# Experts in a sorted order, in pairs of one with 96 slots and one with 64

## The edit

- Expert 0 keeps the first place. The other seven are sorted on the chip by their token counts (`load` is 8 times the count plus the index, then `max` and `max_index`); the three fullest go to the even places, which have 96 slots, the other four to the odd places, which have 64.
- Ranks and combine weights are moved to the new order by a one-hot product (`in_places`).
- The number of rounds follows from expert 0 and the 1st sorted count against 96, and the 4th against 64.
- A 64-slot expert takes two sets of four matmuls for each k tile in place of three. Its slots are doubled to 128 partitions, so that its results lie in two halves.
- The DRAM layout of the weights is by expert; the address of each load is computed from a register that holds the expert of the place. The loop over the first three pairs in SyncE's program is unrolled.

```diff
-CAP = 96
-GRP = CAP // 32
+CAPS = (96, 64)
+SLOT0 = (0, CAPS[0])
+SLOTS = sum(CAPS)
+GRP = CAPS[0] // 32
+HALF = 2
...
+def moe_chunk_of(u):
+
+    kind, e, j = moe_phase(u)
+    return 4 * ("gate", "up", "down").index(kind) + j
...
-            def load_moe(c, u):
+            def load_moe(expert, u):
 
                 w = moe_width(u % PAIR_CHUNKS)
                 j = u % MOE_SLOTS
-                sp.dma_start(moe_slot(j)[:, 0:w], moe_in[c][:, 0:w]).then_inc(moe_full[j], 16)
+                sp.dma_start(moe_slot(j)[:, 0:w], moe_in[expert * 12 + moe_chunk_of(u % PAIR_CHUNKS)][:, 0:w])\
+                    .then_inc(moe_full[j], 16)
...
-                load_moe(u, u)
+                load_moe(0, u)
             sp.wait_ge(route, 1)
             rounds = sp.value_load(cnt_i[0:1, 0:1], min_val=1, max_val=3)
+            experts = [0] + [sp.value_load(place_i[0:1, i:i + 1], min_val=1, max_val=E - 1) for i in range(1, E)]
             with sp.Fori(0, rounds) as r:
-                with sp.Fori(0, 3) as p:
-                    for u in range(MOE_SLOTS, MOE_SLOTS + PAIR_CHUNKS):
-                        sp.wait_ge(moe_used, r * 96 + p * 24 + (u - MOE_SLOTS + 1))
-                        load_moe(p * PAIR_CHUNKS + u, u)
-                for u in range(72 + MOE_SLOTS, 96 + MOE_SLOTS):
+                for u in range(MOE_SLOTS, 96 + MOE_SLOTS):
                     sp.wait_ge(moe_used, r * 96 + (u - MOE_SLOTS + 1))
-                    load_moe(u % 96, u)
+                    c = u % 96
+                    load_moe(experts[2 * (c // PAIR_CHUNKS) + moe_phase(c % PAIR_CHUNKS)[1]], u)
...
+                            for a in range(HALF):
+                                act.activation(sgm[:, a], ps[:, a, 0:UPW], ACT.Silu,
+                                               scale=slot_vs[:, p % 2, 1, 1:2]).then_inc(m_silu, 1)
...
+            chain(dve.scalar_tensor_tensor(out=load[:, 1:E], in0=ps[:, 3, 1:E], scalar=float(E), in1=iot[:, 1:E],
+                                           op0=ALU.mult, op1=ALU.add))
+            chain(dve.scalar_tensor_tensor(out=rk_e[:], in0=ps[:, 2, 0:3 * E].rearrange("p (i e) -> p i e", i=3),
                                            scalar=1.0, in1=msk[:], op0=ALU.add, op1=ALU.mult))
             chain.wait()
+            chain(dve.max(loads[:], load[:]))
+            chain.wait()
+            chain(dve.max_index(place_u[:], loads[:], load[:]))
+            chain.wait()
+            chain(dve.tensor_copy(place[:, 1:4, 0], place_u[:, 0:3]))
+            chain(dve.tensor_copy(place[:, :, 1], place_u[:, 3:7]))
+            chain.wait()
+            placed = place[:].rearrange("p a e -> p (a e)")
+            chain(dve.tensor_tensor(moved[:], placed.unsqueeze(2).to_broadcast([128, E, E]),
+                                    iot[:, 0:E].unsqueeze(1).to_broadcast([128, E, E]), ALU.is_equal))
+            chain.wait()
+
+            def in_places(dst, src):
+
+                chain(dve.tensor_tensor(moves[:], src.unsqueeze(2).to_broadcast([128, 3, E, E]),
+                                        moved[:].unsqueeze(1).to_broadcast([128, 3, E, E]), ALU.mult))
+                chain.wait()
+                chain(dve.tensor_reduce(dst, moves[:], AX.X, ALU.add))
+                chain.wait()
+
+            in_places(rk[:, :, 3], rk_e[:])
...
+                for e in range(2):
+                    chain(dve.tensor_scalar(rk[:, :, r, e:E:2], rk[:, :, 3, e:E:2], -1.0 - CAPS[e] * r, None, ALU.add))
...
+                for e in range(2):
+                    c = slice(2 * n + e, 2 * n + e + 1) if isinstance(n, int) else bass.ds(n * 2 + e, 1)
+                    w, copies = CAPS[e], e + 1
+                    ins = dve.tensor_tensor(
+                        oh[:, :, SLOT0[e]:SLOT0[e] + w * copies].rearrange("p i (h c) -> p i h c", c=w),
+                        iot[:, 0:w].unsqueeze(1).unsqueeze(1).to_broadcast([128, 3, copies, w]),
+                        rks[:, :, c].unsqueeze(3).to_broadcast([128, 3, copies, w]), ALU.is_equal)
+                ins.then_inc(oh_ready, 1)
...
+            for r in (1, 2):
+                chain(dve.tensor_scalar(cnt[:, 4 * r - 4:4 * r - 3], ps[:, 3, 0:1], CAPS[0] * r + 0.5, None, ALU.is_gt))
+                for e in range(2):
+                    chain(dve.tensor_scalar(cnt[:, 4 * r - 3 + e:4 * r - 2 + e], loads[:, 3 * e:3 * e + 1],
+                                            E * (CAPS[e] * r + 1) - 0.5, None, ALU.is_gt))
             chain.wait()
-            dve.tensor_tensor(cnt_i[:, 0:1], cnt[:, 1:2], cnt[:, 2:3], ALU.add).then_inc(route, 1)
+            for r in (1, 2):
+                chain(dve.tensor_reduce(cnt[:, 4 * r - 1:4 * r], cnt[:, 4 * r - 4:4 * r - 1], AX.X, ALU.max))
+            chain.wait()
+            dve.scalar_tensor_tensor(out=cnt_i[:, 0:1], in0=cnt[:, 3:4], scalar=1.0, in1=cnt[:, 7:8], op0=ALU.add,
+                                     op1=ALU.add).then_inc(route, 1)
...
+            in_places(comb[:, :, 0:E], comb_e[:])
...
-                for j in range(3):
-                    got = ps[32 * j:32 * j + 32, 3 + 1, 0:3 * SEL].rearrange("p (i c) -> p i c", c=SEL)
-                    dve.tensor_copy(turned_in[96:128, j, 0:SEQ].rearrange("p (i c) -> p i c", c=128), got[:, 0:2, 0:128])
-                    ins = dve.tensor_copy(turned_in[96:128, j, SEQ:T], got[:, 2, 0:DEC])
+                for u, w in ((0, CAPS[0]), (1, 2 * CAPS[1])):
+                    got = ps[0:w, 3 + u, 0:3 * SEL].rearrange("p (i c) -> p i c", c=SEL)
+                    dve.tensor_copy(turned_in[0:w, u, 0:SEQ].rearrange("p (i c) -> p i c", c=128), got[:, 0:2, 0:128])
+                    ins = dve.tensor_copy(turned_in[0:w, u, SEQ:T], got[:, 2, 0:DEC])
                 ins.then_inc(oht_cp, 2)
...
+                            for a in range(HALF):
+                                dve.wait_ge(m_silu, it * (GRP + HALF) + (GRP + a + 1))
+                                for h in range(HALF):
+                                    q, c = slice(64 * h, 64 * h + 64), UPW * (2 * h + a)
+                                    ins = dve.scalar_tensor_tensor(out=hm[0:64, c:c + UPW], in0=ps[q, 3 + a, 0:UPW],
+                                                                   scalar=slot_v[q, 1, 1:2], in1=sgm[q, a],
+                                                                   op0=ALU.mult, op1=ALU.mult)
...
+                    def y_out_halves():
+
+                        b = y_banks(1)[0]
+                        for h in range(HALF):
+                            q, o = slice(64 * h, 64 * h + 64), slice(64 - 64 * h, 128 - 64 * h)
+                            dve.wait_ge(y_h, it * 4 + (3 + h))
+                            dve.scalar_tensor_tensor(
+                                out=a_hi[o, 4 + 2 * h:6 + 2 * h, 0:DNQ],
+                                in0=ps[q, b, :].rearrange("p (q c) -> p q c", c=DNQ), scalar=slot_v[q, 1, 0:1],
+                                in1=a_hi[q, 4 + 2 * h:6 + 2 * h, 0:DNQ].bitcast(f32),
+                                op0=ALU.mult, op1=ALU.subtract).then_inc(y_l, 1)
...
-                            for a in range(GRP):
+                            for a in range((GRP, HALF)[e]):
                                 for g in range(4):
-                                    t = 32 * (g if g < GRP else a)
-                                    c = i * span + n * (a if g < GRP else GRP)
+                                    if e == 0:
+                                        t, c = (32 * g, n * a) if g < GRP else (32 * a, n * GRP)
+                                    else:
+                                        t, c = 32 * (g % 2), n * (2 * (g // 2) + a)
+                                    c += i * span
                                     q = slice(32 * g, 32 * g + 32)
                                     if kind == "down":
                                         out = ps[q, y_banks(e)[a // 2], n * (a % 2):n * (a % 2) + n]
                                         tokens = hx[e][:, k, t:t + 32]
                                     else:
                                         out = ps[q, a + (GRP if kind == "up" else 0), 0:n]
-                                        tokens = xg[:, k, CAP * e + t:CAP * e + t + 32]
+                                        tokens = xg[:, k, SLOT0[e] + t:SLOT0[e] + t + 32]
...
-                            if last_pair:
-                                tiles, rows = ((a_hi, 0, 0), (a_lo, 0, 0), (a_hi, 1, 2), (a_lo, 1, 2)), CAP
-                            else:
-                                tiles, rows = ((a_hi, 0, 0), (a_lo, 0, 1), (a_lo, 1, 2)), 128
-                            for j, (y, e, t) in enumerate(tiles):
-                                last = pe.matmul(ps[:, scatter_bank(f, last_pair), 0:T], y_part(y, e, f // 2)[0:rows, w],
-                                                 turned_in[0:rows, t], start=j == 0, stop=j == len(tiles) - 1)
```

(137 more changed lines are left out.)

86 lines of the change are left out of this document (35 added, 51 removed).

## The program it belongs to

```python
D_MODEL, N_EXPERTS, TOP_K, D_FF_EXPERT = 1024, 8, 2, 1408

def swiglu(h, w_gate, w_up, w_down):
    return (jax.nn.silu(h @ w_gate) * (h @ w_up)) @ w_down

def moe_swiglu(h, w_router, w_gate, w_up, w_down):
    logits = (h @ w_router).astype(jnp.float32)
    top_v, top_i = lax.top_k(logits, TOP_K)
    gates = jax.nn.softmax(top_v, axis=-1)
    combine = jnp.sum(jax.nn.one_hot(top_i, N_EXPERTS, dtype=jnp.float32) * gates[..., None], axis=-2)
    out = jnp.zeros_like(h)
    for e in range(N_EXPERTS):
        out = out + combine[..., e:e + 1].astype(h.dtype) * swiglu(h, w_gate[e], w_up[e], w_down[e])
    return out

def layer(l, x, k, v, conv_buf, lru_buf, lru_h, p):
    y, conv_buf, lru_buf, lru_h = mixer(rms_norm(x, p['norm_mix'][l]), conv_buf, lru_buf, lru_h, p, l)
    x = x + y
    x = x + cross_attn(rms_norm(x, p['norm_xattn'][l]), k, v, p['w_q'][l], p['w_o'][l])
    h = rms_norm(x, p['norm_ffn'][l])
    f = swiglu(...) if l % 2 == 0 else moe_swiglu(...)
    return x + f, conv_buf, lru_buf, lru_h
```

## Baseline

| | |
|---|---|
| time, median of 3 runs | 1033.06 us (1032.78 to 1033.08) |
| span of the profiled execution | 1030.5 us |
| PE busy, whole span | 1013.3 us (98%) |
| DVE busy | 556.1 us (54%) |
| ACT busy | 384.9 us (37%) |
| DMA, whole span | 295.19 MB, mean 286 GB/s |
| chain that ended last | PE 92%; L2104 33% |
| loads of expert weights | x72 of 1408 KB, x24 of 1536 KB, x8 of 1024 KB |

### Profiler output for the unedited kernel

The page is one execution under the profiler, slowest core; times in us unless marked ns, Lnnn a source line. Parts: engine busy times, 40 slices in busy tenths (PEclk is TensorE's granted clock), DMA queues, the critical chain, the costliest instruction groups (busy, mean ns, idle before and its releaser), DMA issues.

```text
span 1030.5 us, 25087 instructions
## 1 busy us (share of the span) xinstructions
PE 1013.3 (98%) x10837; PEld 810.4 (79%) x10837; DVE 556.1 (54%) x978; ACT 384.9 (37%) x578; POOL 104.5 (10%) x123
## 2 busy tenths in 40 slices
PE   7999999999999999999999999999999999999996
PEld 7999999799999999999999888445544654554454
DVE  5999765588666755677977455213310331231144
ACT  6786462365555444357645155100100010010003
POOL 5113020020000001101312112000000000000000
PEclk9999999999999999999999999999999999999998
DMA  9445779755555653454669968799999999999997
GB/s 357 158 162 204 255 274 384 314 174 198 173 193 170 248 194 124 141 197 142 226 214 358 389 260 337 291 425 368 395 379 394 371 390 385 382 377 367 403 352 329
DMA packets 37231, 295.19 MB, mean 286 GB/s; under 512 B 4272, under 2 KB 4528, under 8 KB 8336
## 3 DMA queue, kind: packets, MB, share of 16 engines
q1 hardware_dynamic: 34928, 284.54, 72.9%
q0 software_dynamic: 2208, 9.23, 2.8%
HBM read 287.14 MB, written 6.58 MB: 285 GB/s over the span
## 4 chain that ended last, share of the span: by engine, by line
PE 92%; DVE 2%; ACT 2%; POOL 1%; issue 1%; DMA 1%; SPq 0%; POOLq 0%; DVEq 0%; ACTq 0%
PE ps L2104 33%; PE ps L1660 16%; PE ps L1661 16%; PE ps L1662 16%; PE ps L1940 1%; PE ps L1906 1%; PE ps L1926 1%; PE ps L1880 1%; PE ps L2140 1%; PE ps L2116 1%; ACT whi L650 1%; PE ps L1805 1%; DMA raw<-dense_in_dram 1%; DVE wlo L1046 1%; POOL sq_x L509 1%
## 5 line engine op out<-in xcount | busy, mean ns | idle before, releaser
L1046 DVE TENSOR_TENSOR wlo<-raw,whi 128x1024 fp32r<-128x1024 f32 (+1 forms) x180 | 238.5, 1342 | 84.6 <-ACT whi L650 78.7
L1660 PE MATMUL ps<-a_hi,whi 128*128 128x264 f32 x928 | 266.7, 287 | 3.8 <-DVE a_lo L1086 3.1
L1661 PE MATMUL ps<-a_lo,whi 128*128 128x264 f32 x928 | 263.9, 284 | 0.0
L1662 PE MATMUL ps<-a_hi,wlo 128*128 128x264 f32 x928 | 263.9, 284 | 0.0
L650 ACT ACTIVATE whi<-raw 128x1024 fp32r<-128x1024 f32 (+1 forms) x179 | 191.7, 1083 | 134.2 <-PE ps L1662 125.0
L1660 PEld LDWEIGHTS ps<-a_hi,whi 128*128 128x128 f32 x928 | 175.6, 189 | 5.8 <-DVE a_lo L1086 1.9
L1661 PEld LDWEIGHTS ps<-a_lo,whi 128*128 128x128 f32 x928 | 175.8, 189 | 0.3
L1662 PEld LDWEIGHTS ps<-a_hi,wlo 128*128 128x128 f32 x928 | 174.9, 188 | 0.0
L2104 PE MATMUL ps<-raw,xg 128*32 128x352 f32 x1536 | 116.6, 460 | 0.0
L2104 PE MATMUL ps<-wide,xg 128*32 128x352 f32 x1536 | 115.1, 459 | 0.0
L2104 PEld LDWEIGHTS ps<-wide,xg 128*32 128x32 f32 x1536 | 50.3, 110 | 63.3 <-issue 63.3
(11 more groups left out here) (319 smaller groups left out, 1554.8 us busy)
## 6 DMA issues: line engine op xcount, KB each, us to landing
raw<-dense_in_dram SPq DMA_DIRECT2D x59, 1024.0 KB, 5.0
raw<-moe_in_dram SPq DMA_DIRECT2D x36, 1408.0 KB, 9.4
wide<-moe_in_dram SPq DMA_DIRECT2D x36, 1408.0 KB, 10.5
raw<-gu_in_dram SPq DMA_DIRECT2D x22, 1024.0 KB, 4.9
raw<-moe_in_dram SPq DMA_DIRECT2D x12, 1536.0 KB, 9.5
wide<-moe_in_dram SPq DMA_DIRECT2D x12, 1536.0 KB, 8.9
raw<-cache_in_dram SPq DMA_DIRECT2D x12, 1024.0 KB, 8.4
wcache<-cache_in_dram SPq DMA_DIRECT2D x12, 1024.0 KB, 7.0
```

Source lines behind the costliest of these rows:

```text
L1046: dve.tensor_tensor(wlo[m % 4][:, 0:w], raw[:, k % RAWS, c:c + w], whi[m % 4][:, 0:w].bitcast(f32), ALU.subtract).then_inc(lo_done, 1)
L1660: pe.matmul(out, w_hi, m_hi_, start=first, stop=False)
L1661: pe.matmul(out, w_hi, m_lo_, start=False, stop=False)
L1662: return pe.matmul(out, w_lo, m_hi_, start=False, stop=last)
```

## Timing with the edit

Faster: a run takes 1.6% less time than it did.

The kernel after takes 1015.68 us (median of 4 runs, 1015.17 to 1016.8) where the kernel before takes 1032.92 us (median of 4): a ratio of 0.9838, with a 95% interval of 0.9824 to 0.9851. It is 17 us faster. The profiled execution spans 1014.0 us after and 1030.5 us before.

What follows compares the result with a forecast made beforehand. The prediction took transfers to become the last stage's limit once 58 us of TensorE work went: first reload at 652 us plus 353 us at 410 GB/s, span near 1005 us; likeliest time 1006 us, range 988 to 1022.

Steps and rivals of the forecast that it cites:

- the forecast's sum: Whole kernel, in spans: first reload at 652 us plus 353 us of transfers, ending near 1005 us.
- its own 2.5 us from span to time: Whole kernel: the profiled span was taken to be 2.5 us below the measured time.
- TensorE alone set the pace before: Last stage before the change: expert matmuls kept TensorE busy 348 us between reloads at 649 and 1013 us.
- The removed matmuls are worth 58 us: Last stage: half the experts drop a third of their matmuls, removing 58 us of TensorE time, all on the path.
- The transfers take 353 us from the first reload to the end, at an estimated 410 GB/s: Last stage to the end: transfers become the limit, 144.6 MB with the output taking 353 us at 410 GB/s.
- Unused loads stand ahead of the output: End of the kernel: the last eight reloads, used by nobody and hidden before, now queue ahead of the output; no separate size.
- Sorting costs 3 us, and the first reload comes at 652 us: Before the first gather: five or six short dependent VectorE operations add 3 us, moving the first reload to 652 us.
- Turning, scatter and gather hide behind the transfers: Last stage: turning, scatter and gather work should hide behind the weight transfers, adding no time.
- the forecast of 978 us for TensorE alone: Whole kernel: if TensorE alone set the time, it would come to about 978 us.
- A second round, if one of four experts has over 64 tokens: Expert loop: an overfull 64-slot expert forces a second round, some 345 us more, about 1350 us; slower given 0.12.

## Review

### Why the kernel became faster by 17 us and not by 58

The forecast was 1006 us (988 to 1022), on the ground that the removed matmuls leave the transfers as the limit. The time, 1015.7 us, lies in the range and 10 us above the forecast. The mechanism was right; two terms were too small. In spans the forecast's sum was 1005 us and the execution measured 1014.0 us: 3.8 us of the difference are the later start, 5.2 us the transfers. (With its own 2.5 us from span to time the sum gives 1007.5 us, not 1006.)

**The main cause.** Half of the experts take two sets of matmuls for each k tile in place of three, which removes 58 us of TensorE's work from a stage where TensorE was the limit. After that the transfer of the weights is the limit, and holds back a large part of the gain. With the reloads of weights cut to a half, the old order takes 1032.5 us, as it does with whole ones (1032.9), and the new order takes 992.2 us in place of 1015.7; with its token-row transposes made equal as well it takes 981.5 us with halved reloads and 1018.6 us with whole ones. So 23 to 37 us of the 58 are lost to the transfers, the longer wait for the output among them.

1. *TensorE alone set the pace before.* Right: the time of the old order didn't move with halved reloads (ratio 0.9993).
2. *The removed matmuls are worth 58 us.* Right, once all else is out of the way. From the first to the last reload the old order took 363.8 us; the new one took 307.3 us with halved reloads and with the token rows transposed in one shape. That is 56.5 us less.
3. *The transfers take 353 us from the first reload to the end, at an estimated 410 GB/s.* The step was right and 5 us short: it was 1014.0 - 655.8 = 358.2 us. The rate was well estimated for as long as the queue was full: from 656 to 1004 us the kernel after moved 408 GB/s on average, 422 to 424 GB/s in stretches without a fetch of token rows and 395 to 399 in those with one (the windows below). The forecast held that rate to the end. In the last 10 us, in which the rest of the unused loads and the output land, it was 198 GB/s, which is 5 us lost. The Trainium skill, on the page DMA: Bandwidth & Descriptors, under Bandwidth, gives 425 GB/s as measured for a load of 16 MB by a core alone; the stretches without a fetch agree.
4. *Unused loads stand ahead of the output.* Right. The ring prefetches eight chunks of a second round that doesn't come. Before, the output landed 2.0 us after SyncE began to wait for it; after, 9.6 us. Without these loads the new order takes 1007.9 us, so they cost 7.8 us.
5. *Sorting costs 3 us, and the first reload comes at 652 us.* It came at 655.8 us, 6.7 us later than before, and 8.6 us later counted from the last router matmuls, which this execution happened to reach earlier. The sort itself was sized about right: in all five traces of the new order without added work the gather starts 7.6 us after the last router matmuls, in both of the old order 5.5 us after, so the sort adds 2.0 us. The missing term is TensorE's clock, which stood at half (granted clock 0.50) for the first gather: 8.6 us in place of 4.5 us, and a slow first chunk on top. The forecast had nothing for it. With nine filler matmuls around the routing, whose results nobody reads, the clock stayed full, the first reload came 4.5 us earlier and the kernel took 1012.1 us, 3.6 us less. The Trainium skill, on the page TensorE: Matmul & The Clock Gate, in Part 1, says that the half clock is the default and that activity of the engine releases it; these runs agree.
6. *Turning, scatter and gather hide behind the transfers.* Right for the time, but the forecast of 978 us for TensorE alone was 14 us short of the 992.2 us that halved reloads gave. Of these, 10.7 us go with the token-row transposes, which now alternate between 96 and 64 rows. A group of 16 took 3.5 us in place of 1.5 us at the full clock, and there are four; and after the first and the third of them the granted clock fell for some us, which cost 3 us more and didn't happen with equal ones. The other 3.5 us are the later start. With whole reloads, making the transposes equal won nothing (1018.6 us). The Trainium skill, on the page TensorEngine Tiling (Array Packing), under Key Properties, says that a change of tiling mode drains TensorE; the list of modes ahead of it has 64-row tiles as modes of their own. The doubling fits that, though no run here looked at the drain itself, nor at 64-row transposes in a row. The trace has both changes slow: 0.23 us from the start of a 96-row transpose to that of the 64-row one behind it and 0.20 us back, against 0.08 us among equal ones.
7. *A second round, if one of four experts has over 64 tokens.* It didn't come: the stage has 4320 matmul records, five sixths of the 5184 before. No row of the kernel before showed the counts, so this part of the forecast held by the inputs and not by its reasoning.

In one line, in spans: 1030.5 before; 58 less for the matmuls, 6.7 more for the later start, 7.6 more for the output behind unused loads, and the rest, 27 us, for TensorE waiting on weights and its slower transposes, which overlap, and a slightly slower tail; 1014.0 after.

The windows of the kernel after by which point 3 goes (the last figure is GB/s):

```profile
700.00:740.00 40.00, 40.00 (x594) 22.96 (x587) 10.20 (x30) 4.97 (x10) 2.11 (x3) 0.96 1.01 398
740.00:780.00 40.00, 40.00 (x529) 18.70 (x531) 6.91 (x15) 3.19 (x7) 0.00 (x0) 1.00 1.01 424
780.00:820.00 40.00, 37.47 (x565) 20.86 (x561) 9.28 (x27) 4.97 (x10) 2.02 (x3) 0.96 1.01 397
820.00:860.00 40.00, 40.00 (x520) 19.29 (x515) 7.85 (x17) 3.02 (x7) 0.00 (x0) 1.00 1.01 422
860.00:900.00 40.00, 35.60 (x549) 19.28 (x545) 7.79 (x25) 2.14 (x5) 2.01 (x3) 0.91 1.01 395
900.00:940.00 40.00, 40.00 (x500) 19.80 (x496) 8.34 (x18) 4.44 (x9) 0.00 (x0) 1.00 1.01 424
940.00:980.00 40.00, 38.12 (x604) 20.66 (x593) 8.79 (x27) 3.72 (x8) 2.01 (x3) 1.00 1.01 399
1004.00:1008.00 4.00, 0.00 (x0) 0.00 (x0) 0.00 (x0) 0.00 (x0) 0.00 (x0) 0.50 0.74 302
1008.00:1012.00 4.00, 0.00 (x0) 0.00 (x0) 0.00 (x0) 0.00 (x0) 0.00 (x0) 0.50 0.45 175
```

What stays open: whether the sort is what lets the clock fall. In the profiled execution of the new order it fell at 637 us, before TensorE waited for the sort; in the four others with the new order and no filler it fell during that wait or after it. In both traces of the old order it didn't fall there. The filler shows only that more work around the sort prevents it. Nor was it tried why the rate of the transfers falls while token rows are fetched, or whether the transposes are slow by the change of shape or by 64 rows as such.

### What to carry to other kernels

Before work is taken from the engine that sets the pace, divide the bytes of the stage by the best rate in the trace: here 144.6 MB at 424 GB/s are 341 us of a 381 us stage and tail, so no more than some 40 us could be won, however many matmuls went. When a stage turns to being bound by transfers, the transfers nobody needs begin to count: here they cost 7.8 us, where before the output had landed after 2.0 us in spite of them. So does a stretch in which the ring is full and nothing moves: here the first reload came 4.5 us earlier with filler, and the time fell by 3.6 us. A run with the reloads cut to a half tells which side binds, and what lies hidden under the limit.

### What was not expected of the hardware

- Transposes of 96 and of 64 rows by turns: 16 took 3.5 us, against 1.5 us for 16 of 96 rows, both at a granted clock of 1.00. Less work took longer. After the first and the third group by turns, with reloads of weights cut to a half, the granted clock also fell, and the 96 matmuls behind them took 8.6 and 8.9 us in place of 7.2 us.
- The granted clock fell to 0.50 for 10 to 17 us around the routing in all five traces of the new order without filler matmuls, and in neither trace of the old one, though TensorE's work up to the sort is the same. The gather, 40 matmuls, then took 8.6 us at half clock against 4.5 us.
- The stage follows its first reload: with the filler matmuls that reload came 4.5 us earlier, and from it to the last reload it took as long as before (332.5 us against 331.6 us).
